# RMS norms of a transformer trunk: Ln and Exp on ScalarE replaced by Sqrt on ScalarE and a reciprocal on VectorE

### What is the reference?

```python
def rms_norm(x, g):
    x32 = x.astype(jnp.float32)
    y = x32 * lax.rsqrt(jnp.mean(x32 * x32, axis=-1, keepdims=True) + RMS_EPS)
    return (y * g.astype(jnp.float32)).astype(x.dtype)

    for i in range(DEPTH):                                  # DEPTH = 2
        hn = rms_norm(h, norm_mix_pre[i])
        mix = even_mixer(hn, ...) if i % 2 == 0 else odd_mixer(hn, ...)   # even_mixer: two more rms_norm
        h = h + rms_norm(mix, norm_mix_post[i])
        hn = rms_norm(h, norm_mlp_pre[i])
        m = jnp.square(jax.nn.relu(hn @ w_mlp_up[i])) @ w_mlp_down[i]
        h = h + rms_norm(m, norm_mlp_post[i])
        gate = jax.nn.sigmoid(rms_norm(h, ple_norm[i]) @ w_ple_gate[i])
        h = h + gate * (p[i] @ w_ple_proj[i])
```

### What was edited?

`root` takes the square root of the mean square plus epsilon in one ScalarE instruction, where it took Ln and then Exp with a scale of -0.5. VectorE then replaces the tile by its reciprocal before it uses it, behind a new semaphore s_R. The semaphore s_ln, by which TensorE knew that OP had been read, goes; s_rt, now raised by Sqrt, takes its place.

```diff
@@ TensorE: OP may be written again @@
-                pe.wait_ge(s_ln, rnd["x1"][0] + 1)
+                pe.wait_ge(s_rt, rnd["x1"][0] + 1)
...
-                        pe.wait_ge(s_ln, no)
+                        pe.wait_ge(s_rt, no)
@@ ScalarE @@
             def root(name, dst):
 
-                no, q, n = rnd[name]
+                _, q, n = rnd[name]
                 act.wait_ge(s_st, q + n)
-                nc.scalar.activation(dst[:], OP[:].rearrange("p h s -> p (h s)"), ACT.Ln, bias=CONST[:, 0:1],
-                                     scale=1.0 / ((DC if name in summed else n) * P)).then_inc(s_ln, 1)
-                act.wait_ge(s_ln, no + 1)
-                nc.scalar.activation(dst[:], dst[:], ACT.Exp, scale=-0.5).then_inc(s_rt, 1)
+                nc.scalar.activation(dst[:], OP[:].rearrange("p h s -> p (h s)"), ACT.Sqrt, bias=CONST[:, 0:1],
+                                     scale=1.0 / ((DC if name in summed else n) * P)).then_inc(s_rt, 1)
@@ VectorE @@
-            def inverse_rms(name):
-                dve.wait_ge(s_rt, rnd[name][0] + 1)
+            def inverse_rms(name, r):
+                no = rnd[name][0]
+                dve.wait_ge(s_rt, no + 1)
+                V_.reciprocal(r[:], r[:]).then_inc(s_R, 1)
+                dve.wait_ge(s_R, no + 1)
...
-                inverse_rms(name)
+                inverse_rms(name, R)
...
-            inverse_rms("cq")
+            inverse_rms("cq", RC)
```

More of the change, by code:

```diff
@@ L545, in program @@
         s_st = sem("s_st")
-        s_ln = sem("s_ln")
         s_rt = sem("s_rt")
+        s_R = sem("s_R")
         s_T = sem("s_T")
@@ L1287, in _ @@
             pe.wait_ge(s_evD, last.dve)
-            pe.wait_ge(s_ln, 3)
+            pe.wait_ge(s_rt, 3)
             attention("even")
@@ L1896, in _ @@
                 low_h("x", c)
-            inverse_rms("x")
+            inverse_rms("x", R)
             low_rank = [[u.tiles[0]] for u in segs["in0a"].iters[0]]
@@ L1927, in _ @@
             project(first[0], 0)
-            inverse_rms("ckv")
+            inverse_rms("ckv", RC)
             norm_cq(2)
@@ L1962, in layer_end @@
                 link(V_.memset(M[:], 0.0))
-                inverse_rms(f"h{l}")
+                inverse_rms(f"h{l}", R)
                 for name in ("mlpa", "mlp"):
@@ L1974, in layer_end @@
                 residual(f"n{l}", f"g{l}")
-                inverse_rms(f"g{l}")
+                inverse_rms(f"g{l}", R)
                 for t in (u.tiles[0] for u in segs[f"gate{l}"].iters[0]):
@@ L1989, in _ @@
             layer_end(0)
-            inverse_rms("x1")
+            inverse_rms("x1", R)
             for name in ("in1p", "in1a"):
```

### What did one profiled run look like?

The page is one execution under the profiler, slowest core; times in us unless marked ns, Lnnn a source line. Parts: engine busy times, 40 slices in busy tenths (PEclk is TensorE's granted clock), DMA queues, the critical chain, the costliest instruction groups (busy, mean ns, idle before and its releaser), DMA issues.

```text
span 3178.6 us, 37130 instructions
## 1 busy us (share of the span) xinstructions
PE 2913.9 (92%) x13684; PEld 2381.1 (75%) x13684; DVE 1241.0 (39%) x1893; ACT 898.4 (28%) x1613; POOL 947.3 (30%) x622
## 2 busy tenths in 40 slices
PE   8996888889999999999999976867889999999999
PEld 5785777767888888876788865756668888888867
DVE  3425777414222222225423147687252222222254
ACT  3304666423110010025200035656340001011141
POOL 2330144342333333342233202121423333333332
PEclk9998999999999999999999986779999999999999
DMA  4336532110111111111235264444201111111111
GB/s 154 126 116 179 126 82 65 74 47 34 47 53 46 46 46 53 46 53 53 80 130 217 80 162 105 113 113 122 80 33 51 49 46 46 51 48 46 60 40 73
DMA packets 73792, 253.67 MB, mean 80 GB/s; under 512 B 9699, under 2 KB 13283, under 8 KB 73367
## 3 DMA queue, kind: packets, MB, share of 16 engines
q1 hardware_dynamic: 58728, 196.35, 20.4%
q10 hardware_dynamic: 14944, 55.74, 4.5%
HBM read 203.99 MB, written 52.78 MB: 81 GB/s over the span
## 4 chain that ended last, share of the span: by engine, by line
PE 80%; DVE 10%; issue 4%; ACT 2%; DMA 2%; POOL 1%; SPq 0%; DVEq 0%; ACTq 0%; POOLq 0%
PE ACC L1035 67%; PE OP L1211 3%; PE ACC L1181 3%; PE TR L1195 3%; PE OP L1105 2%; DVE PT L1796 1%; DVE XL L1653 1%; DVE H L1673 1%; ACT PT L1447 1%; DVE T L1670 1%; PE TR L1224 1%; DVE PB L1785 1%; DVE XF L1842 1%; PE TR L1159 1%; DVE M L1702 0%
## 5 line engine op out<-in xcount | busy, mean ns | idle before, releaser
L873 POOL CAST WH<-RAW 128x1024 fp32r<-128x1024 f32 x203 | 214.2, 1055 | 1544.8 <-PE ACC L1035 1526.2
L1035 PE MATMUL ACC<-XH,WH 128*128 128x512 f32 x1792 | 575.1, 402 | 54.2 <-DVE XL L1653 26.8
L1035 PE MATMUL ACC<-XL,WH 128*128 128x512 f32 x1792 | 557.1, 392 | 0.0
L1035 PE MATMUL ACC<-XH,WL 128*128 128x512 f32 x1792 | 556.5, 392 | 0.0
L875 POOL TENSOR_TENSOR WL<-RAW,WH 128x1024 fp32r<-128x1024 f32 x203 | 491.1, 2419 | 24.8 <-POOL WH L873 1.5
L1035 PEld LDWEIGHTS ACC<-XH,WH 128*128 128x128 f32 x1792 | 338.1, 190 | 153.5 <-issue 72.6
L1035 PEld LDWEIGHTS ACC<-XL,WH 128*128 128x128 f32 x1792 | 339.6, 189 | 71.9
L1035 PEld LDWEIGHTS ACC<-XH,WL 128*128 128x128 f32 x1792 | 339.3, 189 | 71.9
L1409 ACT ACTIVATE HH<-T 128x1024 fp32r<-128x1024 f32 x64 | 67.9, 1061 | 1149.7 <-DVE T L1695 1149.7
L1702 DVE TENSOR_TENSOR M<-M,ACC 128x1024 f32<-128x1024 f32 x128 | 156.3, 1221 | 482.6 <-PE ACC L1035 480.4
L1035 PE MATMUL ACC<-HH,WH 128*128 128x512 f32 x1024 | 316.7, 390 | 3.3 <-DVE M L1702 3.1
(11 more groups left out here) (193 smaller groups left out, 3406.0 us busy)
## 6 DMA issues: line engine op xcount, KB each, us to landing
RAW<-in_w SPq DMA_DIRECT2D x203, 512.0 KB, 3.5
QK<-y_odds SPq DMA_DIRECT2D x128, 256.0 KB, 5.1
y_odds<-HALVES ACTq DMA_DIRECT2D x16, 1024.0 KB, 5.3
QK<-y_foxs SPq DMA_DIRECT2D x48, 256.0 KB, 5.5
y_foxs<-HALVES ACTq DMA_DIRECT2D x8, 1024.0 KB, 5.1
y_kv<-Q ACTq DMA_DIRECT2D x8, 512.0 KB, 2.6
BIAS<-y_f SPq DMA_DIRECT2D x8, 512.0 KB, 7.2
H<-in_xT ACTq DMA_DIRECT2D x8, 512.0 KB, 7.2
```

Of the source, the lines that this page charges most:

```text
L873: nc.gpsimd.tensor_copy(WH[:, slot], RAW[:, slot]).then_inc(s_whi, 1)
L1035: mm = nc.tensor.matmul(acc[:, h * HALF:(h + 1) * HALF], w(k), x[:, k, h * HALF:(h + 1) * HALF], start=first and k == k0 and w is ws and x ...
```

### How long did it take before?

| what | value |
|---|---|
| time, median of 3 | 3180.44 us |
| time of the profiled execution, and its span | 3180.44 us, 3178.6 us |
| TensorE matmul busy | 2913.9 us (92%) |
| VectorE busy | 1241.0 us (39%) |
| ScalarE busy | 898.4 us (28%) |
| GpSimd busy | 947.3 us (30%) |
| chain that ended last | TensorE 80%, VectorE 10%, issue 4%, ScalarE 2% |
| table loads of ScalarE in `root` | 24 of 1.283 us (12 for Ln, 12 for Exp) |
| a stop of TensorE on that chain, at 132.97 us | 3.84 us |

### What did the forecast say?

TensorE, 92% busy, was taken to bound the kernel. The terms 8.4 + 2 + 4 + 2.5 + 1.5 = 18.4 us gave 3198.5 us, with a range of 3191 to 3206 us.

### Faster or slower?

New time over old: 1.0074, so slower.

The changed kernel took 3209.87 us (median of 7 runs, 3206.86 to 3215.98), the kernel before 3183.58 us (median of 7 runs beside them, 3179.97 to 3200.82). The ratio is 1.0074, with a 95% interval of 1.0057 to 1.009: slower by 18 to 29 us, about 23.6 us at the ratio itself. The forecast was 18.4 us on the first three runs of before: 3198.5 us, with a range of 3191 to 3206 us. The profiled execution has a span of 3207.5 us, 28.9 us more than that of before; the seven runs of before alone differ by 21 us, so not all of these 28.9 us belong to the change.

A forecast was written before the change was run, and what follows sets the result against it.

The forecast's parts named there:

- The estimate of the reciprocal: VectorE's reciprocal of 128x1024 in each of twelve norms: about 6.6 us, estimated from 3.35 us for 128x512.
- The norms behind the output projections: After both output projections nothing hides R coming about 4.2 us later, before the residual: 2 x 4.2 = 8.4 us.
- Layer 0's gate: In layer 0's gate, the square for the next norm's first sum has only 0.2 us of slack: 4 us more.
- slower clock: After the stop in layer 0's gate the granted clock falls, as after the stop at 133 us: 2.5 us added.
- The MLP norms: The reciprocal after VectorE clears M overruns the second tile's products by about 1 us, twice: 2 us.
- the low-rank norms at 1.5 us: TensorE's stop at 133 us, in the first projections, hangs on a VectorE chain that also gets later: 1.5 us.
- the norms behind the MLP at nothing: The post-MLP norms should hide their delay, since VectorE later waits over 4 us for ScalarE there anyway.

### Why was the prediction wrong in size and right in sign?

**Main cause.** VectorE's reciprocal of a 128x1024 tile takes 6.55 us and replaces a table load and an Exp pass of together 2.4 us on ScalarE. R is thus 4.2 us later wherever it is awaited, and TensorE stands for that in the two norms behind the output projections, in the low-rank norms and in layer 0's gate; behind the MLP it stands because the delayed operations collide with work of GpSimd. With a short minimum in the reciprocal's place, and everything else of the change kept, the ratio to the kernel before was 0.9986 (0.9974 to 0.9998) instead of 1.0074.

**The estimate of the reciprocal held.** It was scaled from one of half the width (3.35 us) to about 6.6 us; it took 6.55 us. Square root and logarithm cost the same, 1.117 us, and 20 of 24 table loads went. That gave little back: with the short minimum, where the loads and the Exp are gone and no reciprocal stands in their place, the kernel was only 0.0014 of its time faster than before.

**The norms behind the output projections: forecast 8.4 us, measured 8.5 us.** TensorE's stop grew from 9.95 to 14.18 us at each of them, and the stretch to the next root by 4.2 and 4.3 us. With Ln and Exp put back there alone the stretch was 38.23 us again and the ratio 1.0051 (1.0034 to 1.0068).

**Layer 0's gate: forecast 4 us of stop and 2.5 us of slower clock, measured 6.5 us.** The sum of squares for the next norm waited 4.67 us, and then ran at a granted clock of 0.50 (half, 1.2 of 2.4 GHz), 3.54 us instead of 1.90 us. The total fits better than its parts: the stop was 0.7 us longer than forecast, which GpSimd's splitting of the weights made (with that cut short it was 4.0 us), and the slower clock cost some 1.8 us. The 2.5 us does not follow from its row, which showed 3 us at half the clock: that costs 1.5 us. With Ln and Exp put back for the gate norms alone the stretch went from 107.65 to 101.18 us. The gate of layer 1, with no such sum in it, changed by 0.1 us.

**The MLP norms: forecast 2 us, measured less.** TensorE waited 0.4 us for the first eviction in each layer; the tile after came 0.65 us later against the root, so 1.3 us for the two layers. This was then hidden by the clock, by luck: in layer 0 of the kernel before the granted clock fell to 0.57 behind a stop of 2.9 us at the end of the MLP; after the change it stayed at 1.00 behind a stop of the same 2.9 us, which gave back some 1.6 us. Here are the two windows, before and after (the clock is the third number from the end):

```profile
1433.00:1436.00 3.00, 3.00 (x8) 2.19 (x8) 0.00 (x0) 0.53 (x1) 1.31 (x1) 0.57 0.37 134
```

```profile
1447.00:1450.00 3.00, 3.00 (x10) 1.48 (x9) 0.00 (x0) 1.02 (x1) 0.93 (x1) 1.00 0.46 149
```

Nothing in the change explains this. The clock fell in layer 1 of the kernel before too; with the short minimum it fell in layer 0 alone, and in two kernels with a reciprocal in both MLP norms it fell in one layer each.

**The step that failed: the low-rank norms at 1.5 us, and the norms behind the MLP at nothing.** The prediction set the delay of 4.2 us against VectorE's wait of over 4 us behind the MLP, and put 1.5 us without a row on the stop of TensorE in the first projections, at 133 us. Neither term has room for VectorE operations that become longer, and not only later. That stop grew by 5.3 us (3.8 to 9.1), and each norm behind the MLP cost 1.8 to 1.9 us. With Ln and Exp put back for the low-rank norms alone the stop was 4.0 us again. Most of the first and all of the second comes from where the later operations fall: on GpSimd's splitting of the weights, which is released by TensorE and did not move with them. An operation that reads two tiles from SBUF and takes 1.2 to 1.3 us took 1.9 to 3.4 us there. Behind the MLP the delay of 4.2 us alone would just have fitted into a wait of VectorE for ScalarE, 4.38 us in the kernel before:

```profile
1452.03 1.28 DVE L1653 SCALAR_TENSOR_TENSOR XL<-H,GAINS,XH 128x1024 fp32r<-128x1024 f32 x1 [4.38 <-ACT XH L1353]
```

Another 2.8 us of stretching, between R and the end of the second chunk's update, no longer did, and TensorE then stopped for 1.64 us, where it had stopped for 0.27 us:

```profile
1481.78 0.73 PE L1035 MATMUL ACC<-XH,WH 128*128 128x512 f32 x2 [1.64 <-DVE XL L1654]
```

With GpSimd's splitting cut to 32 of 1024 columns in these stages, of both kernels, the change lengthened the stop by 1.7 us, close to the forecast, and the stretch behind the MLP by nothing (44.62 and 44.61 us); 0.18 us of VectorE's wait was then left. So the mechanism forecast for both places was there, and the contention on top of it was left out. That the 1.7 us comes so near to the 1.5 us is partly luck, as no working stood behind the 1.5 us.

The Trainium skill, SBUF — State Buffer, section "Who interferes with whom", states that VectorE and GpSimd share a pair of SBUF ports, that a VectorE instruction with two SBUF inputs contends with a GpSimd instruction that reads SBUF, and that one with a single input, outside of a two-port mode, does not. The trace agrees for the two-input operations, and for the reciprocals, which have one input: the ten of R took 6552 to 6553 ns each, though five of them ran beside the last 0.25 to 0.75 us of a split. Other one-input operations did stretch, one from 0.69 to 2.76 us. An estimate from that rule and from GpSimd's subtract of 2.4 us in the kernel before could have warned of the two terms: a VectorE operation moved onto a split may take up to 2.4 us more. The longest stretch at these places was 2.2 us (1.22 to 3.41 us).

**The total.** 8.5 (output projections), 6.5 (gate), 5.3 (low-rank norms), 3.7 (behind the MLP) and 1.3 (MLP) make 25.3 us, against a forecast of 18.4 us and inside the 18 to 29 us of the ratio's interval. The spans of the two profiled executions differ by 28.9 us; the remainder, 3.4 us more up to the first output projection, 3.2 us more in the second attention and 3.0 us less in the MLPs, is not shown to be an effect of the change. Separately put back, the low-rank, gate and output-projection norms gave 0.0020, 0.0024 and 0.0023 of the ratio, 21 us together; each ratio alone is uncertain by 5 us to either side, and a difference of two by more, so it is the stretches, not the times, that size them. The base mattered too: the median of before was 3180.44 us over three runs and 3183.58 us over seven, 3 us more than the prediction started from. (3180.44 and 18.4 make 3198.8 us; the prediction wrote 3198.5 us.)

### What carries over to other kernels?

Before work moves to an engine with free time, ask who waits for its result: VectorE was 39% busy, yet the 6.55 us stood in front of TensorE at five of the twelve norms: the two behind the output projections, the two low-rank norms and the gate norm of layer 0. When a change delays an engine's operations, look at what runs beside them at the new time; a duration read from the trace holds only for the neighbour that it had. A slack of 4.4 us against a delay of 4.2 us is no slack while an operation in it can stretch by 2 us.

### What did the runs show of the hardware?

The reciprocal costs 6.55 us for 1024 columns, 3.35 us for 512 and 1.75 us for 256: about 6.2 to 6.3 ns for each further column, where a two-input operation of 1024 columns without GpSimd beside it took 1.22 us, about a fifth.

A one-input operation can be slowed too: the minimum of 128x1024 took from 693 to 1304 ns on R, and 1298 and 2687 ns on RC. The four of R that took 1.29 or 1.30 us ran beside the last 0.75 us of a split; the reciprocals in the same four places were not lengthened. That the minimum ran in a two-port mode would fit the rule of the Trainium skill, SBUF — State Buffer, section "Who interferes with whom", but no run here shows the mode.

In the kernel before Ln and Exp, alternating, loaded a table each time (24 loads of 1.283 us in twelve roots). The Trainium skill, ScalarE: Activation LUTs, section "Table sets: the hidden batching unit", has a set that holds both, so that a logarithm followed by an exponential needs one load; this program's trace shows two for each root, and the measurement decides.
